# A streaming encoder step: the attention loop's stages behind the exponentials run one chunk step sooner

## Chip, cores and metric

The kernel runs on one core of one Trainium2 chip. The metric is the device time of one launch in microseconds (us), as the median of several runs. Less is better.

## The reference

One encoder layer is computed for a prompt of 2048 frames and for 32 further frames of another stream (the sample). A combined projection feeds a convolution group, an attention group and a state-space group; their outputs are normed, projected and added, and a feed-forward network follows. The change lies in the attention group. Its frames come in chunks of 64; each query reads the keys of its own chunk and of the two before it, 192 in all:

```python
logits = einsum('bnqhgd,bnkhd->bnhgqk', qg, kc) * HEAD_DIM ** -0.5
logits = logits + rel_bias                       # one table of distances, per head
logits = where(valid, logits, NEG_INF)
m = maximum(logits.max(-1, keepdims=True), sink) # sink: one learned number per head
p = exp(logits - m)
p = p / (p.sum(-1, keepdims=True) + exp(sink - m))
o = einsum('bnhgqk,bnkhd->bnqhgd', p, vc)
```

There are 8 query heads and 2 key heads of 64 columns each, all in float32.

## The kernel before

The program is written engine by engine, with semaphores between them. It has four stages, one after the other: the input projection with the convolution, the state-space mixer (`ssm`), the attention (`attend`), and the output projection with the feed-forward network (`out_and_ffn`), by far the longest. A stage starts when all engines have left the one before.

`attend` first norms queries and keys, turns values and makes the bias tables. Then comes its loop over 33 chunks, `STEPS = NCH + 1`: chunks 0 to 31 are the prompt's, chunk 32 is the sample with 32 queries and 160 keys. For chunk n the work goes through these functions:

- TensorE, `scores(n)` (line 1545): four products of queries and keys into two PSUM banks, of which there are two pairs.
- DVE, `biased(n)` (line 1432): adds the bias, scales by a negative number and takes the minimum, for each of four groups of heads.
- ACT, `exps(n)` (line 1344): four exponentials, each with its row sum.
- DVE, `inverse(n)` (line 1442): one over the sums.
- POOL (lines 1295 and 1296, for the sample 1291): two products that scale the probabilities, the second into `newest`, which holds the chunk's last 64 keys in another layout.
- TensorE, `turn(n)` (lines 1557 and 1564): transposes the probabilities into two PSUM banks, `tb`. There is only this one pair, so a turn also waits until both have been copied out.
- ACT, `evacuate_p(n)` (line 1353), and DVE, `evacuate_rest(n)` (line 1450): copy `tb` to SBUF, each into one of two buffers (`pt1`, `pt2`).
- TensorE, `values(n)` (lines 1578 and 1588): probabilities times values.
- DVE, `evacuate_o(n)` (line 1456): copies the output over the queries' place in `z_t`. SP stores it from there (lines 1248 and 1255).

The order on each engine is written out by hand: a Python loop on every engine emits, at step i, the functions of several chunks, each with its own distance behind i. These loops are the place of the change. `prob`, `newest`, `low`, `rs` and `inv` have four buffers, so that chunks n to n+3 can be under way; `exps(n)` waits for `turn(n-4)`. On POOL the loop has no distances; it takes the chunks as they come.

The first chunks show `L1429` too, which fills in keys that don't exist. Behind the loop the last store (line 1255) has to land before the next stage begins with line 1901 on POOL.

Of the kernel before, what the change touches and what calls it, by code (L numbers as in the profile page):

```python
# [80 lines left out]
def z_at(t):  # L81

    if T_GATE <= t < T_Q:
        return 2 * AW + (t - T_GATE) * OW
    return t * COLS + (EXTRA if t >= T_Q else 0)
# [1013 lines left out]
def attend(nc, w, Z, ident, scratch, mix, T, out):  # L1099
# [10 lines left out]
    with ExitStack() as ctx:  # L1110
# [51 lines left out]
        def queries(n):  # L1162
            return DEC if sample(n) else CHUNK
# [17 lines left out]
        def span(n):  # L1181

            return TILES[n % len(TILES)], n // len(TILES)
# [6 lines left out]
        STEPS = NCH + 1  # L1190
# [110 lines left out]
        @block.scalar  # L1301
        def _(act):

            for n in range(0, SUMS, 2):
                if n >= 4:
                    act.wait_ge(s_sum, n - 3)
                t, c = span(n)
                at, cols = SPAN[c]
                z = z_at(T_Q + t) + at
                act.activation(sq[n % 4][:, 0:cols], Z[:, z:z + cols], ACT.Square).then_inc(s_sq, 1)  # L1310
            act.wait_ge(s_relps, 1)
            act.activation(rel[:], bank[6][0:NHQ, 0:NREL], ACT.Copy).then_inc(s_rel, 1)
            act.wait_ge(s_var, 1)
            act.activation(root[:], var[:], ACT.Sqrt).then_inc(s_root, 1)

            for n in range(VROWS):
                act.wait_ge(s_vt, n + 1)
                src = bank[2 + n % 4]
                if n < 16:
                    act.activation(v_even[:, (n + 1) * P:(n + 2) * P], src[:, 0:P], ACT.Copy).then_inc(s_vrow, 1)  # L1320
                elif n < 33:
                    i = n - 16
                    r = P if i < 16 else CHUNK
                    act.activation(v_odd[0:r, i * P:(i + 1) * P], src[0:r, 0:P], ACT.Copy).then_inc(s_vrow, 1)
                elif n == 33:
                    act.activation(v_new[:], src[0:DEC, 0:P], ACT.Copy).then_inc(s_vrow, 1)
                else:
                    act.activation(kbuf[:, KS:KS + WINDOW], src[:, 0:P], ACT.Copy).then_inc(s_vrow, 1)
            for h in range(2):
                act.wait_ge(s_bps, h + 1)  # L1330
                act.activation(bias[:, h * 2 * KEYS:(h + 1) * 2 * KEYS], bank[h][:, 0:2 * KEYS], ACT.Copy, scale=HD ** 0.5).then_inc(s_bias, 1)
            for h in range(2):
                act.wait_ge(s_bps, h + 3)
                act.activation(bias_s[:, h * 2 * KEYS_S:(h + 1) * 2 * KEYS_S], bank[2 + h][0:2 * DEC, 0:2 * KEYS_S], ACT.Copy, scale=HD ** 0.5).then_inc(s_bias, 1)

            def exps(n):
                act.wait_ge(s_biased, n + 1)
                act.wait_ge(s_sink, 3)
                if n >= 4:
                    act.wait_ge(s_turn, n - 3)  # L1340
                    act.wait_ge(s_inv, n - 3)
                np_, nk = 2 * queries(n), keys(n)
                for c in range(4):
                    ins = act.activation(probs(n)[:, c, 0:nk + 1], logits(n)[:, c, 0:nk + 1], ACT.Exp, scale=-1.0,
                                         bias=low[n % 4][0:np_, c:c + 1], accum_out=rs[n % 4][0:np_, c:c + 1])
                ins.then_inc(s_exp, 1)

            def evacuate_p(n):
                act.wait_ge(s_turn, n + 1)
                if n >= 2:  # L1350
                    act.wait_ge(s_pv, n - 1)
                cols = 4 * 2 * queries(n)
                act.activation(pt1[n % 2][:, 0:cols], tb[0][:, 0:cols], ACT.Copy).then_inc(s_pt, 1)

            for i in range(STEPS + 3):
                if 0 <= i - 3 < STEPS:
                    evacuate_p(i - 3)
                if i < STEPS:
                    exps(i)

        @block.vector
        def _(dve):
# [81 lines left out]
            def evacuate_rest(n):  # L1444

                dve.wait_ge(s_turn, n + 1)
                if n >= 2:
                    dve.wait_ge(s_pv, n - 1)
                rest = DEC if sample(n) else P
                dve.tensor_copy(pt2[n % 2][0:rest, :], tb[1][0:rest, 0:2 * P]).then_inc(s_pt_rest, 1)  # L1450

            def evacuate_o(n):

                dve.wait_ge(s_pv, n + 1)
                nq = queries(n)
                dve.tensor_copy(columns(n), ob[n % 2][:, 0:QT * nq].rearrange("p (m q) -> p m q", m=QT)).then_inc(s_o, 1)

            for i in range(STEPS + 5):
                if i < STEPS:
                    biased(i)  # L1460
                if 0 <= i - 1 < STEPS:
                    inverse(i - 1)
                if 0 <= i - 3 < STEPS:
                    evacuate_rest(i - 3)
                if 0 <= i - 5 < STEPS:
                    evacuate_o(i - 5)

        @block.tensor
        def _(pe):
# [66 lines left out]
            def scores(n):  # L1536
                if n >= 2:

                    pe.wait_ge(s_biased, n - 1)
                nk, np_ = keys(n), 2 * queries(n)  # L1540
                at = KS if sample(n) else n * CHUNK
                for g in range(2):
                    for kv in range(2):
                        rows = slice(kv * HD, (kv + 1) * HD)
                        ins = pe.matmul(sb_[2 * (n % 2) + kv][0:np_, g * nk:(g + 1) * nk], queries_of(n, g)[rows, :],
                                        kbuf[rows, at:at + nk], start=True, stop=True)
                ins.then_inc(s_score, 1)

            def turn(n):
                pe.wait_ge(s_prob, n + 1)  # L1550
                if n:

                    pe.wait_ge(s_pt, n)
                    pe.wait_ge(s_pt_rest, n)
                np_, nk = 2 * queries(n), keys(n)
                for c in range(4):
                    pe.transpose(tb[0][:, c * np_:(c + 1) * np_], probs(n)[:, c, 0:P], ident[0:np_, 0:np_])
                if sample(n):
                    for c in range(4):
                        ins = pe.transpose(tb[1][0:nk - P, c * np_:(c + 1) * np_], probs(n)[:, c, P:nk], ident[0:np_, 0:np_])  # L1560
                else:
                    for g in range(2):
                        two = slice(g * P, (g + 1) * P)
                        ins = pe.transpose(tb[1][:, two], newest[n % 4][:, two], ident[:])
                ins.then_inc(s_turn, 1)

            def values(n):

                if n >= 2:
                    pe.wait_ge(s_o, n - 1)  # L1570
                pe.wait_ge(s_pt, n + 1)
                pe.wait_ge(s_pt_rest, n + 1)
                np_, rest = 2 * queries(n), keys(n) - P
                o = ob[n % 2]
                halves = [(slice(kv * HD, (kv + 1) * HD), slice(kv * 2 * np_, (kv + 1) * 2 * np_)) for kv in range(2)]
                old = v_cache[:] if sample(n) else (v_even, v_odd)[n % 2][:, n // 2 * P:(n // 2 + 1) * P]
                for rows, cols in halves:
                    pe.matmul(o[rows, 0:2 * np_], old[:, rows], pt1[n % 2][:, cols], start=True, stop=False)
                if sample(n):
                    for rows, cols in halves:  # L1580
                        ins = pe.matmul(o[rows, 0:2 * np_], v_new[:][0:rest, rows], pt2[n % 2][0:rest, cols], start=False, stop=True)
                else:

                    up = (n + 1) // 2
                    holders = ((v_odd, up), (v_even, up)) if n % 2 else ((v_even, up + 1), (v_odd, up))
                    for kv, (v, tile) in enumerate(holders):
                        rows = slice(kv * HD, (kv + 1) * HD)
                        ins = pe.matmul(o[rows, 0:2 * np_], v[rows, tile * P + kv * HD:tile * P + (kv + 1) * HD],
                                        pt2[n % 2][rows, :], start=False, stop=True)
                ins.then_inc(s_pv, 1)  # L1590

            for i in range(STEPS + 4):
                if i < STEPS:
                    scores(i)
                if 0 <= i - 3 < STEPS:
                    turn(i - 3)
                if 0 <= i - 4 < STEPS:
                    values(i - 4)


FG = (8, 8, 6)
# [1039 lines left out]
```

## Time and profile before

| | us |
|---|---|
| median of 3 runs | 2388.71 (2388.45 to 2388.76) |
| profiled execution, its own time | 2390.16 |
| its span, first to last instruction | 2388.3 |
| TensorE (PE) busy in the span | 2277.0 (95%) |
| DVE busy | 1082.3 (45%) |
| ACT busy | 1006.9 (42%) |
| POOL busy | 1140.8 (48%) |

The durations that are read from the trace belong to the profiled execution, whose time is 1.45 us above the median. Shares are means over stages with different limits; a stage is read by itself. PE rows are matmuls, whose ends are modelled, PEld rows the loads of their stationary operand.

### The profile page before, as it was taken

The page shows a single profiled execution, that of the slowest core. Times are in us where ns is not written, and L with a number is a line of the kernel's source. Part 1 is how long each engine was busy: PE and PEld are TensorE (multiplying, and loading weights), DVE is VectorE, ACT ScalarE, POOL GpSimd, SP SyncE. Part 2 cuts the span into 40 slices and gives each one's busy share as a digit, 9 for nine tenths or more (in the row PEclk, how much of TensorE's full clock was granted, in tenths as well). Part 3 has the DMA queues.
Part 4 walks back from the last instruction along what each step waited for, and adds up shares of the span by engine and source line. Part 5 has one row for each costly group of instructions (what it writes and reads, how often), then busy time and mean ns, then how long its engine had stood idle before and what let it go on. Part 6 is the DMA issues. An engine that isn't in the chain of part 4 may idle for free.

```text
span 2388.3 us, 32502 instructions
## 1 busy us (share of the span) xinstructions
PE 2277.0 (95%) x12415; PEld 2102.3 (88%) x12415; DVE 1082.3 (45%) x2122; ACT 1006.9 (42%) x1655; POOL 1140.8 (48%) x598
## 2 busy tenths in 40 slices
PE   6998999796699999999999999999999999999998
PEld 5998987453699999999999999999899999999998
DVE  2787797676442434442534432434432345332222
ACT  4654542585343444443434433334343434343432
POOL 3545750153345465545445544454444444455554
PEclk9999999998899999999999999999999999999999
DMA  5544420241344344553333453333353333344443
GB/s 147 144 135 114 105 79 1 80 88 48 85 142 122 115 124 119 150 155 115 98 115 107 139 152 117 97 108 104 111 172 112 105 106 104 108 142 130 131 124 106
DMA packets 533470, 272.12 MB, mean 114 GB/s; under 512 B 97868, under 2 KB 526533, under 8 KB 532805
## 3 DMA queue, kind: packets, MB, share of 16 engines
q1 hardware_dynamic: 533317, 270.05, 39.3%
q8 instruction: 99, 1.62, 0.3%
q14 instruction: 54, 0.44, 0.1%
HBM read 252.65 MB, written 17.43 MB: 113 GB/s over the span
## 4 chain that ended last, share of the span: by engine, by line
PE 72%; DVE 2%; issue 1%; ACT 0%; POOL 0%; DMA 0%; SPq 0%; DVEq 0%; ACTq 0%
PE ffn_bank L138 23%; PE ffn_bank L139 23%; PE ffn_bank L140 23%; PE ffn_bank L2466 1%; PE ffn_bank L2437 1%; PE ffn_bank L2555 1%; DVE ffn_nv L2170 0%; POOL ffn_w_lo L1907 0%; DVE ffn_mt L2116 0%; DMA ahead_w_raw<-in_w_gate 0%; ACT ffn_w_hi L1917 0%; DVE ffn_mt L2180 0%; DVE ffn_xf_lo L2312 0%; PE ffn_bank L2478 0%; DVE ffn_bank L2281 0%
## 5 line engine op out<-in xcount | busy, mean ns | idle before, releaser
L1907 POOL TENSOR_TENSOR ffn_w_lo<-ahead_w_raw,ffn_w_hi 128x1024 fp32r<-128x1024 f32 (+1 forms) x380 | 888.6, 2341 | 917.1 <-ACT ffn_w_hi L1917 916.8
L138 PE MATMUL ffn_bank<-ffn_xf_hi,ffn_w_hi 128*128 128x386 f32 (+5 forms) x1760 | 628.9, 357 | 16.0 <-DVE ffn_xf_lo L2312 11.2
L139 PE MATMUL ffn_bank<-ffn_xf_lo,ffn_w_hi 128*128 128x386 f32 (+5 forms) x1760 | 622.9, 354 | 0.0
L140 PE MATMUL ffn_bank<-ffn_xf_hi,ffn_w_lo 128*128 128x386 f32 (+5 forms) x1760 | 622.0, 353 | 0.0
L1917 ACT ACTIVATE ffn_w_hi<-ahead_w_raw 128x1024 fp32r<-128x1024 f32 (+1 forms) x380 | 391.5, 1033 | 507.3 <-PE ffn_bank L140 327.7
L138 PEld LDWEIGHTS ffn_bank<-ffn_xf_hi,ffn_w_hi 128*128 128x128 f32 x1760 | 332.4, 189 | 32.1 <-issue 17.7
L139 PEld LDWEIGHTS ffn_bank<-ffn_xf_lo,ffn_w_hi 128*128 128x128 f32 x1760 | 333.5, 190 | 12.8 <-issue 0.7
L140 PEld LDWEIGHTS ffn_bank<-ffn_xf_hi,ffn_w_lo 128*128 128x128 f32 x1760 | 333.1, 189 | 12.2
L138 PE MATMUL ffn_bank<-ffn_h_hi,ffn_w_hi 128*128 128x384 f32 (+2 forms) x880 | 312.3, 355 | 3.9 <-DVE ffn_xT L2260 3.6
L139 PE MATMUL ffn_bank<-ffn_h_lo,ffn_w_hi 128*128 128x384 f32 (+2 forms) x880 | 310.9, 353 | 0.0
L140 PE MATMUL ffn_bank<-ffn_h_hi,ffn_w_lo 128*128 128x384 f32 (+2 forms) x880 | 309.9, 352 | 0.0
L2322 DVE TENSOR_TENSOR ffn_xT<-ffn_xT,ffn_bank 128x384 f32<-128x384 f32 (+2 forms) x144 | 71.6, 513 | 325.0 <-PE ffn_bank L140 325.0
L2058 ACT ACTIVATE ffn_a<-ffn_bank,ahead_bias,ahead_taps 128x384 f32<-128x384 f32 (+2 forms) x110 | 76.8, 698 | 319.1 <-PE ffn_bank L140 278.3
L264 POOL TENSOR_TENSOR pin_w_lo<-pin_w_raw,pin_w_hi 128x1024 fp32r<-128x1024 f32 x60 | 143.6, 2397 | 137.8 <-ACT pin_w_hi L278 136.8
L2343 DVE SCALAR_TENSOR_TENSOR ffn_a<-ffn_bank,ahead_taps,ffn_a 128x384 f32<-128x384 f32 (+2 forms) x110 | 71.5, 650 | 247.3 <-ACT ffn_a L2058 247.1
L138 PEld LDWEIGHTS ffn_bank<-ffn_h_hi,ffn_w_hi 128*128 128x128 f32 x880 | 165.7, 188 | 12.8 <-issue 5.4
L2352 DVE TENSOR_TENSOR ffn_bank<-ffn_a,ffn_bank 128x384 f32<-128x384 f32 (+2 forms) x110 | 65.6, 596 | 243.3 <-PE ffn_bank L140 234.3
L139 PEld LDWEIGHTS ffn_bank<-ffn_h_lo,ffn_w_hi 128*128 128x128 f32 x880 | 165.6, 188 | 6.7 <-issue 0.5
L140 PEld LDWEIGHTS ffn_bank<-ffn_h_hi,ffn_w_lo 128*128 128x128 f32 x880 | 165.6, 188 | 6.5
L420 DVE SCALAR_TENSOR_TENSOR pin_bank<-z_t,conv_cw,pin_bank 128x384 f32<-128x384 f32 (+2 forms) x348 | 170.4, 575 | 0.0
L138 PE MATMUL pin_bank<-pin_x_hi,pin_w_hi 128*128 128x384 f32 (+2 forms) x480 | 170.3, 355 | 0.0
L139 PE MATMUL pin_bank<-pin_x_lo,pin_w_hi 128*128 128x384 f32 (+2 forms) x480 | 169.1, 352 | 0.0
(366 smaller groups left out, 3068.6 us busy)
## 6 DMA issues: line engine op xcount, KB each, us to landing
ahead_w_raw<-in_w_gate SPq DMA_DIRECT2D x220, 256.0 KB, 3.3
ahead_w_raw<-in_w_up SPq DMA_DIRECT2D x220, 256.0 KB, 3.3
ahead_w_raw<-in_w_down SPq DMA_DIRECT2D x160, 256.0 KB, 3.1
pin_w_raw<-in_w_in SPq DMA_DIRECT2D x120, 256.0 KB, 3.4
ahead_w_raw<-in_w_out SPq DMA_DIRECT2D x160, 128.0 KB, 2.7
ahead_w_raw<-in_w_down SPq DMA_DIRECT2D x80, 192.0 KB, 2.7
pin_xrow<-in_x_prompt SPq DMA_DIRECT2D x15, 512.0 KB, 6.0
out_y_prompt<-ffn_yrow SPq DMA_DIRECT2D x15, 512.0 KB, 4.6
```

The costliest lines, as they stand in the source:

```text
L138: pe.matmul(out, w_hi, x_hi, start=first, stop=False)
L139: pe.matmul(out, w_hi, x_lo, start=False, stop=False)
L140: return pe.matmul(out, w_lo, x_hi, start=False, stop=last)
L264: pool.tensor_tensor(w_lo[n % 3][:], w_raw[n % 2][:], w_hi[n % 3][:].bitcast(F32), ALU.subtract).then_inc(s_lo, 1)
L420: dve.scalar_tensor_tensor(out=to if last else acc, in0=x, scalar=c, in1=acc, op0=ALU.mult, op1=ALU.add).then_inc(s_acc, 1)
L1907: pool.tensor_tensor(w_lo[n % 3][:, 0:c], w_raw[n % 2][:, 0:c], w_hi[n % 3][:, 0:c].bitcast(F32), ALU.subtract).then_inc(s_lo, 1)
L1917: act.activation(w_hi[n % 3][:, 0:c], w_raw[n % 2][:, 0:c], ACT.Copy).then_inc(s_hi, 1)
L2058: act.activation(a[f % 2][:, 0:fw], gate_b[f % 2][:, HALO:HALO + fw], ACT.Identity, scale=taps[:, 3 * f + 2:3 * f + 3], bias=bias[:, f:f + ...
L2322: ins = dve.tensor_tensor(x[:, o, to:to + n], x[:, o, to:to + n], bk[:, of:of + n], ALU.add)
L2343: dve.scalar_tensor_tensor(out=x[:, 0:fw], in0=g[:, 1:1 + fw], scalar=taps[:, 3 * f + 1:3 * f + 2], in1=x[:, 0:fw], op0=ALU.mult, op1=ALU. ...
L2352: dve.tensor_tensor(u[:, 0:fw], x[:, 0:fw], u[:, 0:fw], ALU.mult).then_inc(s_mul, 1)
L2437: ins = pe.transpose(turn_b[k % 2][:, c:c + P], xrow[:, t, k * P:(k + 1) * P], ident[:])
```

## The change

Five functions are emitted one step sooner: `turn` at distance 2 behind the scores instead of 3, `values` at 3 instead of 4, `evacuate_p` and `evacuate_rest` at 2 instead of 3, `evacuate_o` at 4 instead of 5. `scores`, `biased`, `exps` and `inverse` keep their places, and each engine's loop ends one step sooner. Nothing is computed otherwise, and the buffers are the same.

```diff
@@ ACT
-            for i in range(STEPS + 3):
-                if 0 <= i - 3 < STEPS:
-                    evacuate_p(i - 3)
+            for i in range(STEPS + 2):
+                if 0 <= i - 2 < STEPS:
+                    evacuate_p(i - 2)
                 if i < STEPS:
                     exps(i)
@@ DVE
-            for i in range(STEPS + 5):
+            for i in range(STEPS + 4):
                 if i < STEPS:
                     biased(i)
                 if 0 <= i - 1 < STEPS:
                     inverse(i - 1)
-                if 0 <= i - 3 < STEPS:
-                    evacuate_rest(i - 3)
-                if 0 <= i - 5 < STEPS:
-                    evacuate_o(i - 5)
+                if 0 <= i - 2 < STEPS:
+                    evacuate_rest(i - 2)
+                if 0 <= i - 4 < STEPS:
+                    evacuate_o(i - 4)
@@ TensorE
-            for i in range(STEPS + 4):
+            for i in range(STEPS + 3):
                 if i < STEPS:
                     scores(i)
+                if 0 <= i - 2 < STEPS:
+                    turn(i - 2)
                 if 0 <= i - 3 < STEPS:
-                    turn(i - 3)
-                if 0 <= i - 4 < STEPS:
-                    values(i - 4)
+                    values(i - 3)
```

TensorE, the step that starts the scores of chunk 6, before; the number behind `att_prob` and `att_newest` is the chunk's modulo 4, that behind `att_pt1` and `att_pt2` the chunk's modulo 2:

```order
L1545 MATMUL att_bank0<-att_kbuf,z_t 128x192
L1545 MATMUL att_bank1<-att_kbuf,z_t 128x192
L1545 MATMUL att_bank0<-att_kbuf,att_q_by1 128x192
L1545 MATMUL att_bank1<-att_kbuf,att_q_by1 128x192
L1557 MATMUL att_bank4<-ident,att_prob3 128x128 x4
L1564 MATMUL att_bank5<-ident,att_newest3 128x128 x2
L1578 MATMUL att_bank6<-att_pt10,att_v_even 64x256 x2
L1588 MATMUL att_bank6<-att_pt20,att_v_even 64x256
L1588 MATMUL att_bank6<-att_pt20,att_v_odd 64x256
```

The same step of the change:

```order
L1545 MATMUL att_bank0<-att_kbuf,z_t 128x192
L1545 MATMUL att_bank1<-att_kbuf,z_t 128x192
L1545 MATMUL att_bank0<-att_kbuf,att_q_by1 128x192
L1545 MATMUL att_bank1<-att_kbuf,att_q_by1 128x192
L1557 MATMUL att_bank4<-ident,att_prob0 128x128 x4
L1564 MATMUL att_bank5<-ident,att_newest0 128x128 x2
L1578 MATMUL att_bank7<-att_pt11,att_v_odd 64x256 x2
L1588 MATMUL att_bank7<-att_pt21,att_v_odd 64x256
L1588 MATMUL att_bank7<-att_pt21,att_v_even 64x256
```

Behind the scores of chunk 6 stood the turn of chunk 3 and the values of chunk 2; now the turn of chunk 4 and the values of chunk 3 stand there.

ACT at the start of the loop, as a difference (four exponentials are one chunk's):

```order
 L1344 ACT_TABLE_LOAD
-L1344 ACTIVATE att_prob,att_rs<-att_minus,att_low 128x193 x12
+L1344 ACTIVATE att_prob,att_rs<-att_minus,att_low 128x193 x8
+L1353 ACTIVATE att_pt<-att_bank 128x512
+L1344 ACTIVATE att_prob,att_rs<-att_minus,att_low 128x193 x4
 L1353 ACTIVATE att_pt<-att_bank 128x512
 L1344 ACTIVATE att_prob,att_rs<-att_minus,att_low 128x193 x4
```

The first evacuation stood behind the exponentials of three chunks, and now stands behind those of two, ahead of chunk 2's. POOL and SP have the same order before and after.

## Rows read from the trace of the kernel before

**Rows 1.** Stages: busy PE, PEld, DVE, ACT, POOL; granted clock; DMA share; GB/s.

```profile
473.00:476.00 3.00, 1.26 (x14) 0.87 (x10) 2.56 (x15) 3.00 (x15) 2.29 (x3) 1.00 1.19 242
480.00:556.00 76.00, 76.00 (x599) 44.70 (x595) 58.57 (x297) 66.69 (x246) 43.67 (x55) 1.00 0.34 80
...
568.00:575.00 7.00, 3.35 (x10) 2.07 (x9) 4.02 (x4) 1.34 (x2) 2.91 (x2) 0.50 0.19 54
```

**Rows 2.** Waits, 470 to 566 us: engine, line, released by; total, times, longest.

```profile
POOL att_prob L1295 <- issue: 31.3, 26, 1.2
...
DVE att_minus L1432 <- PE att_bank L1545: 17.7, 27, 0.8
```

**Rows 3.** Timeline, a step mid-loop: start, duration, engine, line, operation, [idle before].

```profile
515.96 0.60 PE L1545 MATMUL att_bank<-att_kbuf,z_t 64*128 64x192 f32 x4
516.81 0.66 PE L1557 MATMUL att_bank<-ident,att_prob 128*128 128x128 f32 x4
516.93 0.42 DVE L1432 CUSTOM_DVE_ANT_0 att_minus<-att_bank,att_bias,att_less 128x192 f32<-128x192 f32 x1 [0.65 <-PE att_bank L1545]
517.62 0.65 PE L1578 MATMUL att_bank<-att_pt,att_v_even 128*64 128x256 f32 x4
517.72 0.60 ACT L1353 ACTIVATE att_pt<-att_bank 128x512 f32<-128x512 f32 x1 [0.27 <-PE att_bank L1564]
518.29 0.17 DVE L1442 RECIPROCAL att_inv<-att_rs 128x4 f32<-128x4 f32 x1
518.40 0.46 ACT L1344 ACTIVATE att_prob<-att_minus,att_low 128x193 f32<-128x193 f32 x1
518.59 1.04 POOL L1295 TENSOR_TENSOR att_prob<-att_prob,att_inv 128x512 f32<-128x512 f32 x1 [1.20 <-issue]
518.78 0.60 PE L1545 MATMUL att_bank<-att_kbuf,z_t 64*128 64x192 f32 x4
519.59 0.62 POOL L1296 TENSOR_TENSOR att_newest<-att_prob,att_inv 128x256 f32<-128x256 f32 x1
519.63 0.66 PE L1557 MATMUL att_bank<-ident,att_prob 128*128 128x128 f32 x4
```

**Rows 4.** Timeline, the start of the loop.

```profile
471.35 0.46 ACT L1344 ACTIVATE att_prob<-att_minus,att_low 128x193 f32<-128x193 f32 x1 [0.51 <-DVE att_low L1432]
473.25 0.18 DVE L1442 RECIPROCAL att_inv<-att_rs 128x4 f32<-128x4 f32 x1 [0.69 <-ACT att_prob L1344]
474.60 0.61 POOL L1296 TENSOR_TENSOR att_newest<-att_prob,att_inv 128x256 f32<-128x256 f32 x1
475.27 0.66 PE L1557 MATMUL att_bank<-ident,att_prob 128*128 128x128 f32 x4 [1.74 <-POOL att_newest L1296]
476.63 0.58 ACT L1353 ACTIVATE att_pt<-att_bank 128x512 f32<-128x512 f32 x1
477.11 0.45 ACT L1344 ACTIVATE att_prob<-att_minus,att_low 128x193 f32<-128x193 f32 x1
477.39 0.63 PE L1557 MATMUL att_bank<-ident,att_prob 128*128 128x128 f32 x4 [0.40 <-DVE att_pt L1450]
480.19 0.66 PE L1557 MATMUL att_bank<-ident,att_prob 128*128 128x128 f32 x4
```

**Rows 5.** Timeline, the end of the loop and the first of the next stage.

```profile
553.44 0.66 PE L1557 MATMUL att_bank<-ident,att_prob 128*128 128x128 f32 x4
...
557.91 0.66 PE L1557 MATMUL att_bank<-ident,att_prob 128*128 128x128 f32 x4
559.51 1.25 POOL L1291 TENSOR_TENSOR att_prob<-att_prob,att_inv 64x640 f32<-64x640 f32 x1 [0.31 <-DVE att_inv L1442]
559.88 0.66 PE L1557 MATMUL att_bank<-ident,att_prob 128*128 128x128 f32 x4
561.85 0.46 PE L1557 MATMUL att_bank<-ident,att_prob 64*128 64x64 f32 x4
567.43 0.20 POOL L1901 MEMSET ffn_ones<- 128x128 f32 x1 [6.67 <-POOLq L1110]
```

## The prediction

> **What bounds the kernel now.** I began with the page's chain of waits and its slices, which put the end of the kernel on TensorE's long feed-forward stage; the changed loop is a short stage before it, from about 470 to 567 us, and whatever time it gains or loses moves everything behind it. So I asked for busy time by stage. Between 480 and 556 us TensorE is busy for 76.00 of 76.00 us at granted clock 1.00, while DVE has 58.57, ACT 66.69 and POOL 43.67 [rows 1]. The waits agree: inside the loop POOL waits 31.3 us in 26 goes and DVE 17.7 us in 27, for TensorE's scores [rows 2].
>
> One step of the timeline shows the order [rows 3]. I write S, T, V for the scores, turns and values on TensorE, B for the biased logits and I for the inverse on DVE, X for the exponentials and EP for the evacuation on ACT, P for the two products on POOL. TensorE starts S at 515.96, T at 516.81, V at 517.62 and the next S at 518.78: 0.85 + 0.81 + 1.16 = 2.82 us with no gap. That is the step; every other engine has idle time in it.
>
> Before the change the step that starts S(i) turns chunk i-3. In [rows 3], B(i) starts at 516.93 and I(i-1), which stands behind B(i) on DVE, at 518.29; POOL starts P(i-1) at 518.59 and its second product ends at 519.59 + 0.62 = 520.21. T(i-1) is not wanted until the step after next (522.45 = 519.63 + 2.82), so there is slack of more than 2 us.
>
> **What the change does, part by part.** No instruction is added or removed; POOL and SP keep their order, and S, B, I, X, P keep their place. Five things move up one step.
>
> *Turns (TensorE).* T(i-1) now stands in the very next step, directly behind S(i+1), where T stands at 519.63. Its input ends at 520.21 and TensorE restarts 0.06 us after POOL's end (474.60 + 0.61 = 475.21 against 475.27 [rows 4]), so 520.27: it is late by 0.64 us. TensorE works in order, so V(i-2) and S(i+2) wait behind it, and S(i+2) releases the next B. That closes a round: S(i) to B(i) 0.97; B(i) to I(i-1) 1.36; I to P 0.30; P to its end 1.62; restart 0.06; T 0.81; V 1.16; then S(i+2) [rows 3, 4]. The sum is **6.28 us for two steps, 3.14 a step**, where TensorE's own work is 5.64. Before, the same round had three steps, 8.46, for it. So one turn of every two stalls for 0.64 us.
>
> *Evacuation on ACT.* EP(i-2) now stands ahead of X(i) and waits for T(i-2); X(i) is queued behind it, and I(i), P(i), T(i) wait for X(i). This is a second round, also of two steps: T to EP 0.91 (516.81 to 517.72 [rows 3]), EP to X 0.48 (476.63 to 477.11), X to I 1.90 (471.35 to 473.25) [rows 4], I to P 0.30, P to T 1.68: 5.27 us. That is under 5.64, so it costs nothing in the steady loop; it has a bearing at both ends.
>
> *Evacuation of the rest and of the output (DVE).* The copy of the rest now waits for T(i-2), and the output copy and B(i+1) queue behind it. B(i+1) cannot start before S(i+1), which follows T and V by 1.97 us and then needs 0.97 more; DVE waits 0.65 us there already [rows 3], so I cost these at nothing. If that cover were gone, each delay would add to the round directly.
>
> *Values (TensorE).* They move with the turns; their inputs are the two evacuations one step back, done long before.
>
> *SP.* Its stores wait for the output copies, which come later, but the queue has nothing else due; the last turn (561.85) to the next stage (567.43) is 5.58 us [rows 5], taken as unchanged.
>
> **The sum**, along the even turns.
> Start: T(0) is at 475.27 in both, since P(0) sets it. T(2) follows by the ACT round, 5.27, at 480.54, against 480.19: +0.35 [rows 4].
> Loop: T(2) to T(28) is 553.44 - 480.19 = 73.25 us now [rows 4, 5]; 13 rounds of 6.28 are 81.64: +8.39.
> End: T(28) to T(32) is 561.85 - 553.44 = 8.41 now, because once the scores run out TensorE steps at 1.97 (557.91 to 559.88 [rows 5]). Afterwards T(30) comes 6.28 later, and T(32) by the ACT round with the shorter last product, 0.91 + 0.48 + 1.90 + 0.30 + 1.25 + 0.06 = 4.90: 11.18 together, +2.77. The step that the loop saves by its shorter tail is in this; it is lost since the last chunk's chain is now waited for bare.
> Total +11.5 us. The profiled execution took 2390.16 us, so 2401.7 in its terms; the median of the runs, 2388.71, lies 1.45 below it, so **2400.2 us**, 0.5% slower.
>
> The one thing the trace of before does not show is TensorE stalling every second step. The shown restart is 0.06 us. Below, POOL's spans are rough: with each round shorter by 0.2 (3.0 us over 15 rounds) and the two end terms gone (3.1), it is 2394. Above, I take the largest pause that a TensorE start shows in the loop's own steps, 0.40 [rows 4], as a further price of 15 stalls: 6.0, so 2406. I take 0.06 because it is the same wait, for the same POOL row, on the same turn.
>
> **Rivals.**
> *The stall does not arise: not slower.* The place is T behind S(i+1). If the round came in under 5.64 us, 0.64 less than its rows, TensorE would stream as now. Then only the ends change: S(3), 0.85, falls behind T(0), and the wait of 0.40 before T(1) [rows 4] is filled: +0.45, 2389.2 us. For it: the miss is small, and POOL's spans are rough. Against it: 0.64 is over a third of the POOL pair of 1.62, and the terms are distances between starts, not modelled ends. Chance 0.08.
>
> *TensorE is not the bound: faster.* Weight loads fill only 44.70 of 76.00 us, 59% [rows 1]. If the rest of the matmul time were waiting which the shorter distance takes away, TensorE's terms of the round (0.97 + 0.81 + 1.16 = 2.94) would shrink to 1.73, the round to 5.07, the step to 2.54: 0.28 less for 32 steps, -9.0, so 2379.7 us. Against it: with the scores gone, while all other engines wait, T and V still take 1.97 = 0.81 + 1.16 [rows 5]; they are TensorE's own length. Chance 0.03. The Trainium skill speaks for this rival: its page Perfetto Trace Analysis (Identifying the Most-Contended Engine) calls matmul busy time a poor measure of headroom and wants the weight loads' share instead; by that rule the loop would have 41% to spare, and here the trace's tail disagrees.
>
> *The clock falls: much slower.* The stalls make TensorE idle for 0.64 of every 6.28 us, 10%. At 568 to 575 us, busy for 3.35 of 7.00, it had 0.50, the 1.2 GHz level [rows 1]. At that level its step is 5.64 us: +2.82 for 32 steps, +90, so 2479; for half the loop 2434. Against it: at 473 to 476 us TensorE was busy for only 1.26 of 3.00 us and kept 1.00 [rows 1], and the stalls ahead are far shorter. Chance 0.03. The Trainium skill's page TensorE: Matmul & The Clock Gate (A second HAM failure mode: psum-queue depth-cycling) tells of a kernel whose short idle times between groups of matmuls sent the clock back and forth; that rule speaks against this change, and the row of 473 to 476 us does not bear it out here.
>
> **How the numbers follow.** The forecast has 0.86. Its bounds, 2394 to 2406, hold it about 19 times in 20, so some 0.8 of all cases, and they are the range; the rivals lie outside. A measurement of this kernel can tell about 0.2%, 4.8 us, from no change, so slower begins at 2393.5. Slower: 0.86 and the clock's 0.03, 0.89. Same: 0.08. Faster: 0.03.
>
> **What would show it.** Right: between 480 and 556 us TensorE busy near 90%; turns (L1557) waiting for POOL's second product (L1296) about 15 times with some 0.6 us each; turns alternately 2.8 and 3.5 us apart; the waits of POOL before its first product and of DVE before the biased logits grown; clock 1.00; the next stage about 11.5 us later and unchanged in itself. Wrong: TensorE still without gaps (first rival), the step under 2.82 (second), a clock below 1.00 in the loop (third), or the turns waiting for the evacuations of ACT or DVE, which would mean that I named the wrong round.

## The result and the profile after

| | before | after |
|---|---|---|
| median of 4 runs, us | 2388.74 (2388.45 to 2389.70) | 2403.26 (2402.67 to 2404.20) |
| profiled execution, us | 2390.16 | 2403.24 |
| its span, us | 2388.3 | 2401.3 |
| PE busy in the span, us | 2277.0 | 2281.7 |

The change makes the kernel slower: after over before is 1.0060, 95% interval 1.0047 to 1.0072, or +14.5 us where +11.5 was forecast. The 2403.26 lies within the range of 2394 to 2406. The interval, +11.2 to +17.2 us, holds the forecast too, so the medians alone don't tell which of its terms were off; the traces do.

Busy time by stage in the profile of after (columns as in [rows 1]):

```profile
480.00:556.00 76.00, 69.27 (x528) 40.01 (x528) 52.18 (x266) 58.10 (x218) 38.66 (x48) 0.99 0.32 70
473.00:476.40 3.40, 0.49 (x7) 0.20 (x4) 2.50 (x16) 3.17 (x16) 1.59 (x2) 0.85 1.09 352
476.40:482.40 6.00, 5.93 (x28) 3.97 (x28) 2.31 (x11) 3.64 (x14) 2.71 (x5) 0.52 0.82 8
```

The first line answers to the second of [rows 1]: TensorE, which was busy for all of the 76 us, now is for 69.27 (91%), at clock 0.99. The other two are news, and the prediction has nothing of the kind: around the first turn the clock fell, to 0.52 for six microseconds. The 0.99 is the end of that; from 482.4 to 556 us the clock is 1.00.

Waits of after, 470 to 579 us (columns as in [rows 2]):

```profile
PE att_bank L1557 <- POOL att_newest L1296: 12.0, 17, 3.0
...
DVE att_minus L1432 <- PE att_bank L1545: 28.8, 29, 2.1
...
POOL att_prob L1295 <- issue: 40.8, 27, 1.8
```

The first line is new in kind: TensorE's turns wait for POOL's second product 17 times. The longest, 3.0 us, is T(0). In the timeline fourteen others are the odd turns from T(3) to T(29), with 0.56 or 0.57 us each, and T(30) and T(31) have 0.24 and 0.97. DVE's waits for TensorE and POOL's before its first product, 17.7 and 31.3 us in [rows 2], have grown with the slower step. POOL's row names "issue" and no engine, before and after; that it waits for TensorE's scores, as the prediction says, is read from the order of the timeline.

One round in the timeline of after, mid-loop (columns as in [rows 3]):

```profile
514.01 0.59 PE L1545 MATMUL att_bank<-att_kbuf,z_t 64*128 64x192 f32 x4
514.87 0.66 PE L1557 MATMUL att_bank<-ident,att_prob 128*128 128x128 f32 x4
514.98 0.42 DVE L1432 CUSTOM_DVE_ANT_0 att_minus<-att_bank,att_bias,att_less 128x192 f32<-128x192 f32 x1 [1.27 <-PE att_bank L1545]
516.34 0.17 DVE L1442 RECIPROCAL att_inv<-att_rs 128x4 f32<-128x4 f32 x1
516.65 1.04 POOL L1295 TENSOR_TENSOR att_prob<-att_prob,att_inv 128x512 f32<-128x512 f32 x1 [1.84 <-issue]
517.65 0.61 POOL L1296 TENSOR_TENSOR att_newest<-att_prob,att_inv 128x256 f32<-128x256 f32 x1
518.32 0.66 PE L1557 MATMUL att_bank<-ident,att_prob 128*128 128x128 f32 x4 [0.56 <-POOL att_newest L1296]
519.12 0.65 PE L1578 MATMUL att_bank<-att_pt,att_v_even 128*64 128x256 f32 x4
520.29 0.59 PE L1545 MATMUL att_bank<-att_kbuf,z_t 64*128 64x192 f32 x4
521.14 0.66 PE L1557 MATMUL att_bank<-ident,att_prob 128*128 128x128 f32 x4
```

From S at 514.01: B 0.97 later, I 1.36, P 0.31, P's end 1.61 (517.65 + 0.61 = 518.26), T 0.06, V 0.80, the next S 1.17: 6.28 us, the round that was forecast. The turns are 3.45 us apart (514.87 to 518.32), then 2.82 (to 521.14).

The start of the loop in after, TensorE's rows:

```profile
476.47 1.12 PE L1557 MATMUL att_bank<-ident,att_prob 128*128 128x128 f32 x4 [2.98 <-POOL att_newest L1296]
...
477.94 1.01 PE L1545 MATMUL att_bank<-att_kbuf,z_t 64*128 64x192 f32 x4
...
479.53 1.11 PE L1557 MATMUL att_bank<-ident,att_prob 128*128 128x128 f32 x4
...
483.54 0.65 PE L1557 MATMUL att_bank<-ident,att_prob 128*128 128x128 f32 x4
```

T(0) waits 2.98 us, where it waited 1.74 [rows 4]: the scores of chunk 3, which stood ahead of it, now stand behind it (477.94). Its four transposes and those of T(1) take 1.12 and 1.11 us, against 0.66 and 0.63 before [rows 4]; at 483.54, T(2), it is 0.65 again.

To add up, the loop is cut at turns. In after the stalls fell on the odd turns, so the cuts are T(0), T(3) and T(29), and for the last piece T(32). All are distances between starts, the first from S(0), the last to the next stage's first matmul (L2437):

| us | S(0) to T(0) | T(0) to T(3) | T(3) to T(29) | T(29) to T(32) | T(32) to next stage | sum |
|---|---|---|---|---|---|---|
| before | 6.32 | 7.73 | 72.94 | 5.91 | 5.77 | 98.67 |
| after | 6.32 | 10.52 | 81.46 | 7.79 | 5.76 | 111.85 |
| difference | 0 | +2.79 | +8.52 | +1.88 | 0 | +13.18 |
| forecast, in the same cuts | 0 | +0.36 | +8.70 | +2.45 | 0 | +11.51 |

The starts that this rests on and that are not shown above are, in before (its T(28) and T(32) are in [rows 5]):

```profile
468.95 0.60 PE L1545 MATMUL att_bank<-att_kbuf,z_t 64*128 64x192 f32 x4 [0.52 <-ACT att_bias_s L1334]
...
483.00 0.66 PE L1557 MATMUL att_bank<-ident,att_prob 128*128 128x128 f32 x4
...
555.94 0.66 PE L1557 MATMUL att_bank<-ident,att_prob 128*128 128x128 f32 x4
...
567.62 1.51 PE L2437 MATMUL ffn_bank<-ident,ahead_xrow 128*128 128x128 f32 x6 [3.20 <-PEq L1110]
```

and in after (S(0), T(3), T(28), T(29), T(31), POOL's product for T(32), T(32), the next stage):

```profile
470.15 0.60 PE L1545 MATMUL att_bank<-att_kbuf,z_t 64*128 64x192 f32 x4 [0.52 <-ACT att_bias_s L1334]
...
486.99 0.66 PE L1557 MATMUL att_bank<-ident,att_prob 128*128 128x128 f32 x4 [0.57 <-POOL att_newest L1296]
...
565.00 0.66 PE L1557 MATMUL att_bank<-ident,att_prob 128*128 128x128 f32 x4
...
568.45 0.66 PE L1557 MATMUL att_bank<-ident,att_prob 128*128 128x128 f32 x4 [0.56 <-POOL att_newest L1296]
...
574.27 0.65 PE L1557 MATMUL att_bank<-ident,att_prob 128*128 128x128 f32 x4 [0.97 <-POOL att_newest L1296]
...
574.76 1.25 POOL L1291 TENSOR_TENSOR att_prob<-att_prob,att_inv 64x640 f32<-64x640 f32 x1 [0.55 <-DVE att_inv L1442]
...
576.24 0.46 PE L1557 MATMUL att_bank<-ident,att_prob 64*128 64x64 f32 x4
...
582.00 1.51 PE L2437 MATMUL ffn_bank<-ident,ahead_xrow 128*128 128x128 f32 x6 [3.19 <-PEq L1110]
```

The forecast's row is its own sum cut one turn later: T(2) and T(28) each followed by a step of 2.82. These cuts put one stall of the change into the second piece and take one out of the fourth. By the prediction's own cuts, along the even turns, only the start is off:

| us | S(0) to T(0) | T(0) to T(2) | T(2) to T(28) | T(28) to T(32) | T(32) to next stage | sum |
|---|---|---|---|---|---|---|
| before | 6.32 | 4.92 | 73.25 | 8.41 | 5.77 | 98.67 |
| after | 6.32 | 7.07 | 81.46 | 11.24 | 5.76 | 111.85 |
| difference | 0 | +2.15 | +8.21 | +2.83 | 0 | +13.18 |
| forecast | 0 | +0.35 | +8.39 | +2.77 | 0 | +11.51 |

A step below is the piece from T(3) to T(29), divided by 26. In before this gives 2.805 and not 2.82, since its last step, without scores, is only 2.50 (553.44 to 555.94).

The two profiled executions differ by 13.08 us, about what the loop grew by; S(0) starts 1.20 us later in after, and what stands behind the loop takes about 1.3 us less, on code that no edit touches. The medians differ by 1.4 more, because the profiled execution of before lay 1.42 above its median (2388.74) and that of after lies on its own.

### The profile page after: what moved, and what is told of

Same layout as the page of the kernel before. It is cut to its first block, busy times and chain, and to the rows that moved or that the text cites. A ratio compares the mean times of both kernels' runs of the same rounds, so it can differ in the third digit from the quotient of the medians.

```text
span 2401.3 us, 32502 instructions
## 1 busy us (share of the span) xinstructions
PE 2281.7 (95%) x12415; PEld 2103.8 (88%) x12415; DVE 1083.0 (45%) x2122; ACT 1005.9 (42%) x1655; POOL 1140.5 (47%) x598
## 4 chain that ended last, share of the span: by engine, by line
PE 72%; DVE 2%; issue 1%; ACT 0%; POOL 0%; SPq 0%; DMA 0%; ACTq 0%
PE ffn_bank L138 23%; PE ffn_bank L139 23%; PE ffn_bank L140 23%; PE ffn_bank L2466 1%; PE ffn_bank L2437 1%; PE ffn_bank L2555 1%; DVE ffn_nv L2170 0%; POOL ffn_w_lo L1907 0%; DVE ffn_mt L2116 0%; ACT ffn_w_hi L1917 0%; DMA ahead_w_raw<-in_w_gate 0%; DVE ffn_mt L2180 0%; PE ffn_bank L2478 0%; DVE ffn_bank L2281 0%; DVE ffn_nv L2205 0%
```

## The experiments

The theory for the steady loop was that one round of two steps sets the loop, S, B, I, P, T, V and the next S, 6.28 us, and that POOL's pair is in it. The rivals: the evacuations that now stand ahead of the exponentials set it (ACT's round); the order turn, then values, is at fault; the loop's ends or the clock are. In every run "before" was timed beside it, and is 2388.36 (e1 to e4), 2389.88 (e5 to e8) and 2389.23 us (e9 to e12). "The loop" is S(0) to the next stage, 98.67 before and 111.85 in the change.

### e1 and e2: POOL's second product twice, in the change and in the kernel before

The added product goes to a tile that nothing reads by then.

```diff
                     pool.tensor_tensor(p[:, :, 0:P], p[:, :, 0:P], by.to_broadcast([np_, 4, P]), ALU.mult)
+                    pool.tensor_tensor(spread[:, (n % 4) * 256:(n % 4 + 1) * 256]...,
+                                       ...the operands of the second product..., ALU.mult)
                     pool.tensor_tensor(newest[n % 4][:]...
```

> The change, with POOL's second product of every prompt chunk done twice (the first time into space that nothing reads any more), so POOL's part of a chunk grows by the 0.62 us of that row. Theory A (the loop is set by the round scores, biased logits, inverse, POOL, turn, values, scores over two steps, measured at 6.27 us): the round grows to 6.89, the step from 3.13 to 3.45, 0.31 more for about 31 steps, so +9.6 us over the change: 2412 to 2414 us, turns alternately 2.8 and 4.1 us apart, TensorE waiting for POOL about 16 times with 1.2 us. Rival B (TensorE's own work, or its clock, makes the loop long, and POOL is beside it): POOL has 1.2 to 1.8 us of idle time before each chunk, so the time stays within 1 us of 2403.3.

> The kernel before, with the same second product done twice. Theory A: with the turn one step later the round has three steps, 8.46 us, for 6.89 us of work, so the loop stays at 2.82 us a step; the first turn comes 0.6 us later, and if the clock falls in that longer wait up to 2.5 us more: 2389 to 2392 us. If POOL's work counted by itself, 33 times 0.62 would be +20 us: 2409.

Measured: e1 2408.95 us, ratio 1.0086 (1.0071 to 1.0101); T(3) to T(29) 88.90, so 3.419 a step instead of 3.133; the loop 120.78, +8.93 on the change. The turns of e1 in its timeline, and its wait (line 1561 is the turn there):

```profile
515.71 0.65 PE L1561 MATMUL att_bank<-ident,att_prob 128*128 128x128 f32 x4 [0.47 <-POOL att_newest L1300]
519.20 0.66 PE L1561 MATMUL att_bank<-ident,att_prob 128*128 128x128 f32 x4 [0.60 <-POOL att_newest L1300]
```

```profile
PE att_bank L1561 <- POOL att_newest L1300: 19.3, 30, 3.6
```

Nearly every turn waits now. That is not the pattern that was expected, nor quite the size: 2412 to 2414 us, 3.45 a step and some 16 waits of 1.2 us. The two turns of a round share the wait, 3.49 and 3.35 us apart; together these are 6.84 us, and the round was expected at 6.89. e2 is 2389.91 us, ratio 1.0008 (0.9999 to 1.0017): the same POOL work costs the loop of the kernel before 0.62 us, 0.58 of it ahead of T(0), and its step stays at 2.805. Busy time of e2 between 482 and 556 us shows why (columns as in [rows 1]):

```profile
482.00:556.00 74.00, 74.00 (x584) 43.74 (x582) 57.45 (x293) 64.79 (x239) 57.62 (x80) 1.00 0.30 83
```

POOL has 57.62 us there and TensorE still no gap. So POOL's time is on the path in the change alone. Against the added 0.6 us a chunk, half of it, 0.29 a step, reaches the step, as a round of two steps says.

### e3: the evacuation on ACT twice

The added copy, too, goes to a tile that nothing reads by then.

```diff
+                act.activation(spread[:, (n % 2) * 512:(n % 2) * 512 + cols], tb[0][:, 0:cols], ACT.Copy)
                 act.activation(pt1[n % 2][:, 0:cols], tb[0][:, 0:cols], ACT.Copy).then_inc(s_pt, 1)
```

> The change, with ACT's evacuation of every turn done twice (the first time into space that nothing reads any more): 0.6 us more for ACT in each step, in front of the exponentials. Theory A: the round over turn, evacuation, exponentials, inverse, POOL, turn grows from 5.27 to 5.87 us for two steps, still under 6.27, so only both ends of the loop grow: 2403 to 2405 us. Rival C (the evacuation that now stands ahead of the exponentials, not the inverse behind the biased logits, closes the round that binds): 0.6 us more for every two steps, +9 to +10 us: 2412 to 2414.

Measured: 2402.06 us, just under what was expected, 1.0058 (1.0042 to 1.0075); T(3) to T(29) 81.46, to the hundredth that of the change; the loop 112.17, +0.32, all of it behind T(29). The wait in its trace is also the change's own:

```profile
PE att_bank L1558 <- POOL att_newest L1296: 12.0, 17, 3.0
```

ACT's round has room, as it was forecast to have; this rival falls for the steady loop.

### e4 and e10: values ahead of the turn, and the output copy ahead of the other one

e4 swaps the values and the turn on TensorE; e10 has that swap and this one on DVE:

```diff
-                if 0 <= i - 2 < STEPS:
-                    evacuate_rest(i - 2)
                 if 0 <= i - 4 < STEPS:
                     evacuate_o(i - 4)
+                if 0 <= i - 2 < STEPS:
+                    evacuate_rest(i - 2)
```

> The change, with TensorE's order within a step turned round: scores, values, turn in place of scores, turn, values; all distances stay. Theory A: the turn then stands 1.16 us later in its step, more than the 0.6 us by which POOL is late, so the round falls to 5.11 us of TensorE's 5.64 and the stall goes: 2.82 to 2.85 us a step, about 10 us less than the change; the slower start and end stay: 2391 to 2396 us. Rival B or C: nothing of it depends on the place of the values, so the step stays at 3.13 and the time within 1.5 us of 2403.3.

> Scores, values, turn on TensorE as in the run with the values first, and on DVE the output copy ahead of the copy of the rest. Theory E (that run stood at 2.88 us a step since the values wait for the output copy, which stood behind the copy of the rest, which waits for the turn): the round turn, rest, output, values is opened, the step falls to 2.82, 1.7 us less in the loop: 104.5 to 105 us from first scores to the next stage, against 106.4. If something else held it at 2.88, no change.

Measured: e4 2397.21 us, 1.0035 (1.0022 to 1.0048). POOL no longer stops TensorE, but the step is 2.884, not 2.82, and the time came out above what was expected. What was missed is in e4's timeline:

```profile
515.29 0.65 PE L1557 MATMUL att_bank<-ident,att_prob 128*128 128x128 f32 x4
...
516.20 0.42 DVE L1450 COPY att_pt<-att_bank 128x256 f32<-128x256 f32 x1 [0.33 <-PE att_bank L1564]
516.54 0.41 DVE L1456 COPY z_t<-att_bank 128x256 f32<-128x256 f32 x1
517.01 0.20 PEld L1578 LDWEIGHTS att_bank<-att_pt,att_v_odd 128*64 128x64 f32 x4 [0.29 <-DVE z_t L1456]
...
518.17 0.66 PE L1557 MATMUL att_bank<-ident,att_prob 128*128 128x128 f32 x4
```

The values now wait for an output bank, that is for DVE's output copy, and this copy stands behind the copy of the rest, which waits for the turn. That is a round of one step, T to T, 2.88 us. TensorE shows no gap for it:

```profile
481.00:556.00 75.00, 75.00 (x574) 43.14 (x573) 61.23 (x284) 61.02 (x234) 41.03 (x52) 1.00 0.30 70
```

It is busy for 75.00 of 75.00 us at 2.884 a step, so a full row alone doesn't show that nothing is waited for. e10 takes the queueing away: 2.817 a step, the loop 104.00 (a little under what was expected), the time 2393.69 us, 1.0019 (1.0009 to 1.0028). Its busy time:

```profile
482.00:556.00 74.00, 74.00 (x581) 43.65 (x580) 60.23 (x287) 61.79 (x236) 41.24 (x52) 1.00 0.29 71
```

So the reading of e4 holds, and the turns at distance 2 cost no step time once values fill the 0.64 us by which they are late.

### e5: the inverse in the middle of the biased logits

```diff
                 for c in range(4):
+                    if c == 2 and n:
+                        inverse(n - 1)
...
-                if 0 <= i - 1 < STEPS:
+                if i == STEPS:
                     inverse(i - 1)
```

> The change, with DVE's inverse of a chunk put between the second and the third of the four operations of the next chunk's biased logits, in place of behind all four. Theory A: the inverse leaves 0.68 us sooner, the round falls from 6.27 to 5.6 us for two steps, under TensorE's 5.64, and the step goes back to 2.82: about 8 to 9 us less than the change: 2393 to 2396 us. Rivals B and C: 2403.3 within 1.5 us, since neither TensorE's work nor ACT's evacuation changes.

Measured: 2393.84 us, 1.0015 (1.0006 to 1.0024); 2.817 a step. I starts earlier behind the same S, the round drops under TensorE's 5.64, and the stall is gone with distances, engines and orders otherwise those of the change. Busy time of e5, loop and start:

```profile
482.00:556.00 74.00, 74.00 (x580) 43.70 (x578) 57.05 (x289) 64.05 (x234) 41.89 (x52) 1.00 0.30 73
475.50:481.00 5.50, 5.50 (x27) 3.41 (x25) 3.18 (x16) 3.82 (x15) 3.23 (x4) 0.52 0.75 8
```

What is left, 103.04 against 98.67, is the two ends; the clock at the start is 0.52, as in the change.

### e6 and e9: four idle matmuls ahead of the first turn

Their product is read by nobody; they only keep TensorE at work.

```diff
                     scores(i)
+                if i == 2:
+                    for _ in range(4):
+                        pe.matmul(tb[0][:, 0:384], ident[:], kbuf[:, 0:384], start=True, stop=True)
```

T(0) overwrites the product. e6 has this alone, e9 this and e5.

> The change, with four more products of 384 columns on TensorE between the scores of chunk 2 and the first turn, into the bank that the turn then overwrites: they only keep TensorE at work in its wait of 2.98 us. Theory D (part of the miss is that the granted clock fell to 0.52 after that wait): the first turn starts at the same time, the clock stays at 1.00, the first to the fourth turn take about 8.1 to 8.5 us in place of 10.52, and the time falls by 2 to 2.5 us, to about 2401. If the clock is not the cause of the slow start, nothing falls, or the products delay the first turn: 2403 to 2404.

> The change with both repairs: DVE's inverse between the second and the third operation of the biased logits, and four more products on TensorE that only keep it at work ahead of the first turn. Theory A with D (the loss has three parts that add: the stalls of the loop, the clock at the start, the bare chain at the end): the first to the fourth turn take 8.0 to 8.3 us as with the filler alone, the loop runs at 2.82 us a step, the end keeps its 1.9 us; from first scores to the next stage 101 to 101.5 us, 2.4 to 2.8 more than before, so 2391 to 2392.5 us. If the parts hang together, the sum comes out elsewhere by more than 1 us.

Measured: e6 2400.89 us, 1.0043 (1.0029 to 1.0057); T(0) to T(3) is 8.10 in place of 10.52, and the step stays at 3.133. Its TensorE rows, then busy time:

```profile
472.47 2.85 PE L1597 MATMUL att_bank<-att_kbuf,ident 128*128 128x384 f32 x8
...
475.52 0.66 PE L1557 MATMUL att_bank<-ident,att_prob 128*128 128x128 f32 x4 [0.20 <-POOL att_newest L1296]
...
480.80 0.66 PE L1557 MATMUL att_bank<-ident,att_prob 128*128 128x128 f32 x4 [0.67 <-POOL att_newest L1296]
...
487.07 0.66 PE L1557 MATMUL att_bank<-ident,att_prob 128*128 128x128 f32 x4 [0.56 <-POOL att_newest L1296]
```

```profile
473.00:475.00 2.00, 2.00 (x8) 1.04 (x6) 1.50 (x9) 2.00 (x10) 1.14 (x2) 1.00 0.98 395
475.50:481.00 5.50, 4.81 (x38) 3.12 (x39) 3.17 (x16) 4.57 (x18) 3.22 (x4) 1.00 0.78 7
482.00:556.00 74.00, 67.33 (x523) 38.95 (x519) 50.96 (x258) 57.42 (x216) 38.51 (x48) 1.00 0.30 71
```

T(0) starts when it did (6.31 after S(0)), the clock stays at 1.00, and the transposes take 0.66. T(2) follows T(0) by 5.28 us (480.80) and T(4) follows T(2) by 6.27 (487.07), and the stalls fall on the even turns, as the prediction had them. So the slow start was the clock's: the edit adds those matmuls alone, and T(2) follows T(0) 1.79 us sooner (7.07 to 5.28). The rest of the 2.42 is one stall, which the change has ahead of T(3) and e6 has not; 0.43 comes back at the end (8.22 against 7.79). Its loop is 109.84, +11.17, so the whole gain is 2.01. e9 is 2391.72 us, 1.0013 (1.0003 to 1.0022), loop 101.34: the two repairs add up, 8.8 from e5 (111.85 to 103.04) and 1.7 from the matmuls (103.04 to 101.34). The second lies ahead of T(2), where T(0) to T(2) goes from 7.12 to 5.41, nearly the 1.79 of e6; without the stalls there is none to fall ahead of T(3).

### e7 and e8: the evacuations alone, and the kernel before once more

e7 has the loops of ACT and DVE from the change and TensorE's loop from before.

> One part of the change alone: the evacuations on ACT and DVE stand one step sooner, the turns and the values on TensorE where they stood before. Theory A: the loop needs the turn in the near step for its stall; with the old turn all rounds have slack, TensorE sets 2.82 a step, and only the end of the loop is some 1 to 2 us longer: 2389 to 2391 us. Rival C (the waits that the moved evacuations put ahead of the exponentials and the biased logits are the loss): most of the change's 14.5 us is there, 2398 to 2403.

> The kernel before, profiled once more, to see how much the stages outside the loop vary from one execution to the next: the loop began 1.20 us later in the profile of the change than in that of before, on the same code. If that is chance, the loop's start in this profile lies elsewhere by some tenths to 1.5 us, while the loop's own length, first scores to the next stage, stays at 98.5 us within 0.3.

Measured: e7 2390.84 us, 1.0006 (0.9997 to 1.0015), which the medians can't tell from no change; the step is 2.805, the loop 100.69, +2.02: 0.37 up to T(3) and 1.66 behind T(29). The longer step needs the move of turn and values, then, and the evacuations' new places have their price at the ends; which of the two engines asks it, this run doesn't tell. e8, a single run, is 2388.68 us with a loop of 98.65, against 98.67 in the first profile: the loop repeats within 0.02 us. Its S(0) starts at 468.94, where the first profile had 468.95, so the shift that was expected of chance is not there.

### e11 and e12: releasing the turn in two parts, in the change and in the kernel before

```diff
-                    pool.tensor_tensor(p[:, :, 0:P], ..., ALU.mult)
+                    pool.tensor_tensor(p[:, :, 0:P], ..., ALU.mult).then_inc(s_older, 1)
...
             def turn(n):
-                pe.wait_ge(s_prob, n + 1)
+                pe.wait_ge(*((s_prob, n + 1) if sample(n) else (s_older, n + 1)))
...
                 else:
+                    pe.wait_ge(s_prob, n + 1)
                     for g in range(2):
```

> The change, with POOL's two products released one by one: the turn's first four transposes wait for the first product alone, the last two for the second. Theory A: the turn is held up by 0.56 us in every second step since it waits for the second product of 0.62; its first part takes about 0.5 us, so nearly all of the wait is hidden: 2.82 to 2.87 us a step, and the time 7 to 9 us under the change, 2393 to 2396. Rivals B and C: 2403.3 within 1.5 us.

> The kernel before with the same two releases, as the version that might beat both: the loop is bound by TensorE's own 2.82 us a step, so only the first turn gains, 0.6 us at most, and what follows it must wait for the second product: 98.0 to 98.7 us from first scores to the next stage against 98.67, the time within 1 us of the kernel before.

Measured: e11 2394.39 us, 1.0022 (1.0012 to 1.0032), 2.916 a step, a little over what was expected. From its timeline:

```profile
518.11 1.04 POOL L1295 TENSOR_TENSOR att_prob<-att_prob,att_inv 128x512 f32<-128x512 f32 x1 [1.39 <-issue]
519.11 0.61 POOL L1296 TENSOR_TENSOR att_newest<-att_prob,att_inv 128x256 f32<-128x256 f32 x1
519.21 0.66 PE L1557 MATMUL att_bank<-ident,att_prob 128*128 128x128 f32 x4
519.78 0.20 PEld L1565 LDWEIGHTS att_bank<-ident,att_newest 128*128 128x128 f32 x2 [0.15 <-POOL att_newest L1296]
520.15 0.65 PE L1579 MATMUL att_bank<-att_pt,att_v_even 128*64 128x256 f32 x4
```

The first four transposes no longer wait (519.21, at the end of the first product), but the last two do, and V starts 0.37 behind them: 0.97 + 1.36 + 0.30 + 1.61 + 0.06 + 0.37 + 1.17 = 5.84 us for two steps, 2.92 a step, still above 2.82. I had left the second release out of the sum. Its first turn waited 2.4 us, and the clock behind it was 0.56. e12 is 2389.64 us, 1.0003 (0.9994 to 1.0011): T(0) starts 0.57 sooner, T(0) to T(3) is 0.58 longer, the loop 98.66. No version here is faster than the kernel before.

## Why the prediction was right, and where it was not

- **The round** was right in place and size: 6.28 us forecast, 81.46 / 13 = 6.27 measured; turns 2.82 and 3.45 us apart, so each second turn is late by 0.63 us where 0.64 was forecast (its row shows 0.56 as idle, since the ends of matmuls are modelled); +8.21 us against +8.39. e1 and e2 show that POOL's pair is in it, e5 that the inverse's place is, e4 and e10 that the order of turn and values is, and e7 that without the move of turn and values the step stays. The price that I feared for each restart, up to 0.40 us, does not appear: T starts 0.06 behind POOL.
- **ACT's round** was right to cost nothing in the steady loop (e3).
- **The step that failed is "Start: T(0) is at 475.27 in both ... T(2) follows by the ACT round, 5.27 ... +0.35".** T(0) does stay where it was, 6.32 us behind S(0). But moving it ahead of S(3) lengthens the idle time before it from 1.74 to 2.98 us, which I did not count, though my first rival names the move of S(3); and the clock went to the 1.2 GHz level: T(2) follows T(0) by 7.07 us (476.47 to 483.54). The term measured +2.15. With the clock held, in e6, it is 5.28 - 4.92 = +0.36, so the ACT round itself was sized rightly. I had weighed the clock for the loop alone, by a stretch with the shorter wait [rows 1].
- **The end** was right in size, +2.83 for +2.77, and in part by luck. T(32) comes 4.97 us after T(30) where the ACT round was to give 4.90. But POOL's product for it ends at 576.01 and T(32) starts at 576.24: it follows T(31), which waited 0.97 us for POOL, by TensorE's own 1.97 (574.27 to 576.24), so another path of nearly the same length ended last. In e6, where T(32) does wait for POOL, the same distance is 4.80.
- **The sum.** The start's 1.80 us too little, the loop's 0.18 too much and the end's 0.06 too little take 11.51 to 13.19, the loop's measured 13.18 but for rounding. The range held because it was wide against the start's miss. All three terms of e6, +0.36, +8.18 and +2.65, are within about 0.2 us of the forecast.
- **The median.** I took off 1.45 us for the profiled execution of before. After's own profiled execution is at its median, so this came out 1.4 too low. Over the 14 profiles, S(0) starts anywhere from 467.0 to 470.2 us, behind code that no edit touches; that is more than this offset, and no run tells what causes it. But an offset of that size is common here: in the eleven other runs with an edit (all but e8), the median less its before differs from what the loop grew by -1.5 us (e1, e11) to +1.1 (e4). The change's 14.5 against 13.2 is +1.3.
- **Rivals.** "The stall does not arise" is false by the waits of after. "TensorE is not the bound" is false by e5 and e10: with the stall gone the step returns to 2.817 and no lower, TensorE busy for 74.00 of 74.00 us, while weight loads fill 43.70, 59%. It is the common step of before, e5, e9 and e10 that tells this, not the busy share, which is as full in e4 at 2.884. The Trainium skill's page Perfetto Trace Analysis (Identifying the Most-Contended Engine) wants headroom judged by the weight loads' share and by the share of peak arithmetic. The 41% that the first leaves was not to be had by any version here, and the second was not worked out. "The clock falls" is false for the loop, 1.00 with its stalls, and true for the start. The Trainium skill's page TensorE: Matmul & The Clock Gate (A second HAM failure mode: psum-queue depth-cycling) tells of frequent short idle times between groups of matmuls that moved the clock back and forth. The short ones of this loop did not, so its trace does not bear that out; the one long wait ahead of the first turn did move it.

What stays open is the cause of the medians' 1.4 us, which the loop doesn't have, and of the shifts of S(0).

## What to carry to other kernels

Where a consumer moves one step nearer, add up the round that it closes through every in-order queue, divide by the steps that the round spans, and compare with the bound engine's own step: here 6.28 / 2 against 2.82, where before three steps gave the same round 8.46. An engine whose own work already sets the step, as TensorE's did here, gains nothing from its inputs being asked for sooner; the move can only use up slack. And look at what stood ahead of the moved instruction at the start of the loop: it may have been what kept TensorE from idling.

## What the hardware showed that was not expected

One wait decided the clock of the next six microseconds. Ahead of the first turn TensorE idled 1.74 us before (clock 1.00 from 473 to 476 us, [rows 1]), 2.41 us in e11 (0.56 behind it) and 2.98 us in the change (0.52) and e5 (0.52); with 2.85 us of useless matmuls in that place it stayed at 1.00 (e6, and the same in e9). Yet behind 2.31 us in e2 the transposes of T(0) took the same 0.66 us as in the kernel before:

```profile
474.17 0.66 PE L1561 MATMUL att_bank<-ident,att_prob 128*128 128x128 f32 x4 [2.31 <-POOL att_newest L1300]
```

In e2 the scores of chunk 3 stand ahead of that wait and in e11 behind it, so these runs don't tell the length of the wait from what TensorE did before it. The low clock cost the change 1.79 us up to T(2) and 2.01 over the loop, by e6. Fourteen idle times of 0.56 us, one in every 6.27, left the clock at 1.00.
